# Layer 1's v projection of the gating unit, spread over layer 0's output steps and layer 1's first mixer items

**Trace summary.** How to read it: one execution, slowest core, us unless ns; L and a number is a source line. 1 busy time by engine, 2 the same in 40 slices (tenths; PEclk the granted TensorE clock), 3 DMA queues, 4 the chain that set the end, 5 groups by cost and what they waited for, 6 DMA issues and landing times.

```text
span 1626.7 us, 27903 instructions; the slowest of 8 cores (1618.3 to 1626.7 us)
## 1 busy us (share of the span) xinstructions
PE 1517.3 (93%) x8674; PEld 735.2 (45%) x8674; DVE 876.8 (54%) x1632; ACT 642.4 (39%) x1492; POOL 346.8 (21%) x410
## 2 busy tenths in 40 slices
PE   4788999999899999999877998999999999999997
PEld 1244444555444444444433444445544444444443
DVE  1276575677534343434678756667764344443455
ACT  5173614666431222222556353366653222222244
POOL 0010012555210101000443010255541000100036
PEclk9888999999999999999999999999999999999999
DMA  8944414222918376252975023322277005323057
GB/s 256 219 77 62 60 26 59 46 40 51 153 17 107 42 102 73 44 79 27 228 220 111 2 33 55 41 46 46 50 116 96 1 3 63 39 28 52 1 187 240
DMA packets 157711, 130.11 MB, mean 80 GB/s; under 512 B 63572, under 2 KB 145060, under 8 KB 156544
## 3 DMA queue, kind: packets, MB, share of 16 engines
q0 software_dynamic: 81424, 57.51, 26.8%
q1 hardware_dynamic: 76144, 70.81, 15.9%
HBM read 152.92 MB, written 19.78 MB: 106 GB/s over the span
## 4 chain that ended last, share of the span: by engine, by line
PE 77%; DVE 8%; ACT 5%; issue 4%; DMA 4%; SPq 1%; DVEq 0%; POOL 0%; ACTq 0%; POOLq 0%
PE bank L353 72%; DMA arena<-w_in 2%; DMA arena<-ada_w 1%; DVE arena L1208 1%; PE bank L623 1%; PE bank L625 1%; PE bank L631 1%; DVE arena L1389 1%; DVE arena L1401 1%; DVE arena L1422 1%; DVE arena L1373 1%; ACT arena L819 1%; DVE arena L1286 1%; DVE arena L1139 0%; DVE arena L1409 0%
## 5 line engine op out<-in xcount | busy, mean ns | idle before, releaser
L353 PE MATMUL bank<-arena 128*128 128x512 bf16 (+2 forms) x7456 | 1393.5, 346 | 12.1 <-DVE arena L1040 4.9
L353 PEld LDWEIGHTS bank<-arena 128*128 128x128 bf16 (+1 forms) x7456 | 634.9, 99 | 716.2 <-issue 45.0
L1355 DVE TENSOR_TENSOR arena<-bank,arena 128x512 f32<-128x512 f32 (+1 forms) x240 | 142.8, 598 | 319.8 <-PE bank L353 313.7
L936 ACT ACTIVATE arena<-bank 128x512 f32<-128x512 f32 (+1 forms) x240 | 125.2, 522 | 445.6 <-DVE arena L1362 216.1
L1594 POOL TENSOR_TENSOR arena<-arena 128x1024 f32<-128x1024 f32 (+1 forms) x34 | 85.7, 2521 | 154.9 <-DVE arena L1373 88.3
L1531 POOL TENSOR_SCALAR arena<-arena 128x256 bf16<-128x256 f32 x120 | 108.6, 921 | 38.0 <-DVE arena L1317 37.9
L1258 DVE TENSOR_TENSOR arena<-arena,bank 128x512 bf16<-128x512 bf16 (+1 forms) x80 | 46.1, 593 | 66.8 <-ACT bank L847 66.8
L1462 POOL DMA_DIRECT2D arena<-w_oa x8 | 6.1, 765 | 326.9 <-PE bank L353 319.4
L847 ACT ACTIVATE bank<-bank 128x512 f32<-128x512 f32 (+1 forms) x80 | 39.5, 508 | 72.3 <-PE bank L353 72.3
L1401 DVE SCALAR_TENSOR_TENSOR arena<-bank,arena 128x512 f32<-128x512 f32 (+1 forms) x68 | 47.9, 745 | 34.3 <-ACT arena L983 34.3
L1477 POOL DMA_DIRECT2D arena<-w_in x22 | 19.9, 910 | 211.3 <-PE bank L353 113.1
(11 more groups left out here) (147 smaller groups left out, 1161.2 us busy)
## 6 DMA issues: line engine op xcount, KB each, us to landing
arena<-w_in POOLq DMA_DIRECT2D x22, 1024.0 KB, 15.4
arena<-xin SPq DMA_DIRECT2D x32, 512.0 KB, 11.0
arena<-w_in POOLq DMA_DIRECT2D x24, 512.0 KB, 16.1
arena<-ada_w SPq DMA_DIRECT2D x8, 1024.0 KB, 14.0
arena<-ada_w POOLq DMA_DIRECT2D x8, 1024.0 KB, 16.0
x1s<-arena SPq DMA_DIRECT2D x16, 512.0 KB, 5.0
arena<-x1s SPq DMA_DIRECT2D x16, 512.0 KB, 6.2
y<-arena SPq DMA_DIRECT2D x16, 512.0 KB, 3.7
```

What stands on the lines that cost most here:

```text
L353: ins = pe.matmul(out, lhsT=lhs(k), rhs=rhs(k), start=(k == 0), stop=(k == n - 1))
L936: act.activation(out=gsg[i][:, 0:Wd], in_=banks[bank("M.g", l, dm, bi, i)][:, 0:Wd], func=AF.Sigmoid).then_inc(*ev("act_M", "M.sig", l, dm ...
L1355: dve.tensor_tensor(out=t_, in0=p, in1=gsg[i][:, 0:Wd], op=ALU.mult).then_inc(*ev("dve_M", "M.mul", l, dm, bi, i))
```

**Old kernel.**

| | us |
|---|---|
| time, median of 3 runs | 1630.46 (1629.84 to 1632.56) |
| profiled execution, its own time | 1628.25 |
| its span, slowest core (cores 1618.3 to 1626.7) | 1626.7 |
| TensorE busy | 1517.3 (93%) |
| VectorE busy | 876.8 (54%) |
| ScalarE busy | 642.4 (39%) |
| GpSimd busy | 346.8 (21%) |

**Reference program.**

```python
def sgu_mixer(u, v, norm_g, w_s, b_s):          # branch B, 128-token chunks
    vn = layernorm(v, norm_g)
    vr = vn.reshape(B, nc, L, SGU_GROUPS, SGU_GW)
    wm = jnp.tril(w_s[:, :L, :L])
    s = jnp.einsum('gij,bnjgc->bnigc', wm, vr) + bias
    return u * s.reshape(B, T, D_B), vn         # vn of the sample rows is an output

def mixer_layer(x, c, pool_hist, gla_state, pos0, lp):   # two layers of this
    h = rmsnorm(x, pre_g) * (1.0 + scale) + shift
    a, g_a, u, v_b, g_b, q, k, v_c, g_c, z_lr, g_m = split_cols(h @ w_in)
    y_a, new_hist = pool_mixer(a, pool_hist, pos0, pool_w, pool_scale)   # A
    y_a = y_a * jax.nn.silu(g_a)
    y_b, v_rows = sgu_mixer(u, v_b, sgu_g, sgu_w, sgu_b)                 # B
    y_b = y_b * jax.nn.silu(g_b)
    ...                                                                  # C: gated linear attention
    m = sum of sigmoid(gm_i) * branch_i
    out = m @ w_out
    x = x + gate * rmsnorm(out, post_g)
```

**Change tried.** In layer 1 the v projection of tile t is issued in output step t+9 (`VLAG`), behind that step's output projection; those steps now reach to 25, the last nine or so inside stage A. Its statistics run at the end of VectorE's step n for tile n-9. The reciprocal root is no longer ScalarE's logarithm and exponential but a power on GpSimd, behind that step's residual addition. VectorE's small product and ScalarE's scaled copy of the tile stand at the head of the step after. The same GpSimd power serves the norms of output steps 17 to 19; the ones before keep ScalarE. The rows go to where branch B's results will stand (`ycat`, groups 4 to 7; tile 16 elsewhere) instead of `vnb`, in both layers. The residual tiles move in SBUF, the last two blocks of stage A are taken in turn by group (`AITEMS`), the sample rows' output is made in step 26 rather than behind B's first item, and the weights of layer 1 take other places and moments.

```diff
+        VLAG = 9
+        def vrows(t, g0, g1):
+            R = TILES[t][1]
+            if t == 16:
+                return vn16[0:R, g0 * 128:g1 * 128].rearrange("p (g c) -> p g c", c=128)
+            return ycat[0:R, 4 + g0:4 + g1, t * 128:t * 128 + 128]
-        AORD = (0, 1, 2, 4, 3)
+        AITEMS = [(bi, g) for bi in range(3) for g in range(4)] + [(bi, g) for g in range(4) for bi in (4, 3)]
...
# weight_plan, layer 1
-    w(1, "a", 5 * K8, K8, ("C.full.q", 0, 19))
+    w(1, "vb", 5 * K8, K8, ("C.full.q", 0, 19))
-    w(1, "ga", 2 * K8, K8, ("M.full.p", 0, 7, 4, 2))
-    w(1, "vb", 3 * K8, K8, ("M.full.p", 0, 7, 4, 2))
-    w(1, "u", 4 * K8, K8, ("M.full.p", 0, 7, 4, 2))
+    w(1, "a", 2 * K8, K8, ("M.full.p", 0, 7, 4, 2), ("O.full", 0, 6, 1))
+    w(1, "ga", 3 * K8, K8, ("O.full", 0, 8, 1))
+    w(1, "u", 4 * K8, K8, ("O.full", 0, 11, 1))
...
# pe_A, act_A, dve_A: layer 0's output steps inside stage A
-                    if l == 1 and it < 5:
+                    if l == 1 and it < 9:        # 11 on ScalarE, VectorE, GpSimd
                         pe_Ostep(pe, 0, NTILE + it)
...
+        def pe_V(pe, l, t):
+            c0, R = TILES[t]
+            if t == 0:
+                pe.wait_ge(*at("w", l, "vb"))
+            if l == 1 and (t % 4 == 0):
+                pe.wait_ge(*at("P0.hT", 1, min(t + 3, 16)))
+            b = fill(pe, "main", ("B.v", l, t), ("B.vn", l, t) if t < 16 else ("B.vs", l))
+            mm8(pe, banks[b][0:R, :], lambda k: hT[:, k, c0:c0 + R], lambda k: W[l, "vb"][:, k, :]).then_inc(
+                *ev("pe_B", "B.full.v", l, t))
...
         def pe_B(pe, l):
-            for t in range(NTILE):
+            for t in range(NTILE if l == 0 else 0):
+                pe_V(pe, l, t)
...
# pe_Ostep, at its end
+            if l == 0 and 0 <= n - VLAG < NTILE:
+                pe_V(pe, 1, n - VLAG)
...
+        def act_vn(act, l, t):
+            R = TILES[t][1]
+            st = stB[t % 3]
+            act.wait_ge(*at("B.nmr", l, t))
+            act.activation(out=vrows(t, 0, 4), in_=banks[bank("B.v", l, t)][0:R, :].rearrange("p (g c) -> p g c", c=128),
+                           func=AF.Identity, scale=st[0:R, 8:9], bias=st[0:R, 9:10]).then_inc(*ev("act_B", "B.vn", l, t))
...
# act_Ostep, at its head
+            if l == 0 and 0 <= n - VLAG - 1 < NTILE:
+                act_vn(act, 1, n - VLAG - 1)
-            if has_o or has_x:
+            if (n < NTILE or l == 1) and (has_o or has_x):      # the Ln and Exp of the step
...
+        def dve_vstat(dve, l, t):
+            R = TILES[t][1]
+            st = stB[t % 3]
+            dve.wait_ge(*at("B.full.v", l, t))
+            if t >= 3:
+                dve.wait_ge(*at("B.vn", l, t - 3))
+            dve.bn_stats(out=st[0:R, 0:6], in_=banks[bank("B.v", l, t)][0:R, :]).then_inc(*ev("dve_B", "B.bn", l, t))
+            dve.wait_ge(*at("B.bn", l, t))
+            dve.bn_aggr(out=st[0:R, 6:8], in_=st[0:R, 0:6]).then_inc(*ev("dve_B", "B.var", l, t))
+        def dve_vnmr(dve, l, t):
+            R = TILES[t][1]
+            st = stB[t % 3]
+            dve.wait_ge(*at("B.rstd", l, t))
+            dve.scalar_tensor_tensor(out=st[0:R, 9:10], in0=st[0:R, 6:7], scalar=-1.0, in1=st[0:R, 8:9],
+                                     op0=ALU.mult, op1=ALU.mult).then_inc(*ev("dve_B", "B.nmr", l, t))
...
# dve_Ostep, at its head
+            if l == 0 and 0 <= n - VLAG - 1 < NTILE:
+                dve_vnmr(dve, 1, n - VLAG - 1)
+            if l == 0 and n == VLAG + 17:
+                dve_vrows(dve, 1)
...
# dve_Ostep, at its end
+            if l == 0 and 0 <= n - VLAG < NTILE:
+                dve_vstat(dve, 1, n - VLAG)
...
+        def pool_pow(pool, out, ms, key):
+            pool.tensor_scalar(out=out, in0=ms, scalar1=EPS, scalar2=None, op0=ALU.add).then_inc(*ev("pool_O", "eps", *key))
+            pool.wait_ge(*at("eps", *key))
+            pool.tensor_tensor(out=out, in0=out, in1=mhalf[0:out.shape[0], :].broadcast_to(list(out.shape)),
+                               op=ALU.pow).then_inc(*ev("pool_O", *key))
+        def pool_Ostep(pool, l, n):
+            t, tx, tv = n - 1, n - 3, n - VLAG
+            st = stO[n % 6]
+            if l == 0 and NTILE <= n < NTILE + 3:
...
+                pool_pow(pool, st[:, d], st[:, d], ("O.rstd", 0, n))
+            if 0 <= t < NTILE:
+                R = TILES[t][1]
+                pool.wait_ge(*at("O.t", l, t, 1))
+                pool.wait_ge(*at("O.x", l, t))
+                pool.tensor_tensor(out=xo[t % NXO][0:R, :], in0=xo[t % NXO][0:R, :], in1=tO[t % 2][0:R, :],
+                                   op=ALU.add).then_inc(*ev("pool_O", "O.add", l, t))
+            if l == 0 and 0 <= tv < NTILE:
+                R = TILES[tv][1]
+                pool.wait_ge(*at("B.var", 1, tv))
+                pool_pow(pool, stB[tv % 3][0:R, 8:9], stB[tv % 3][0:R, 7:8], ("B.rstd", 1, tv))
```

More of the change, by code:

```diff
@@ L255, in emit_program @@
         hrow = r([16, 512], F32)
-        orow = r([16, 512], F32)
+        orow = [r([16, 512], F32) for _ in range(2)]
         r = Region(arena, MT_O, CO_O)
-        vnb = r([128, 17, 512], BF16)
-        vs = r([128, 512], F32)
         ssb = [r([128, 512], F32) for _ in range(2)]
@@ L265, in emit_program @@
         r = Region(arena, SC_O, EX_O)
+        r = Region(arena, SC_O + 7360, EX_O)
         stB = [r([128, 16], F32) for _ in range(3)]
+        vs = r([128, 512], F32)
+        vn16 = Region(arena, EX_O + 8192, ARENA_B)([128, 512], BF16)
+        mhalf = rc([128, 1], F32)
         r = Region(arena, MT_O, CO_O)
@@ L297, in emit_program @@
         tM = [r([128, 512], F32) for _ in range(2)]
-        r = Region(arena, YC_O + 4 * NT * 2, MT_O)
         NXO = 9
-        xo = [r([128, 1024], F32) for _ in range(NXO)]
+        r = Region(arena, YC_O, YC_O + 4 * NT * 2)
+        xo = [r([128, 1024], F32) for _ in range(4)]
+        r = Region(arena, YC_O + 8 * NT * 2, MT_O)
+        xo += [r([128, 1024], F32) for _ in range(NXO - 4)]
         tO = [r([128, 1024], F32) for _ in range(2)]
@@ L481, in pe_A @@
                     continue
-                bi, g = AORD[it // 4], it % 4
+                bi, g = AITEMS[it]
                 c0, Wd, tl = BLOCKS[bi]
@@ L550, in pe_B @@
                     *ev("pe_B", "B.full.u", l, it))
+                if l == 1 and it == 0:
+                    pe_A_y(pe, l, 18)
                 if g == 0:
@@ L555, in pe_B @@
                     R = TILES[t][1]
-                    ins = pe.matmul(banks[b][:, i * 128:i * 128 + R], lhsT=vnb[0:R, t, gs], rhs=WT[0:R, g, 0:R],
+                    ins = pe.matmul(banks[b][:, i * 128:i * 128 + R], lhsT=vrows(t, g, g + 1)[:, 0, :], rhs=WT[0:R, g, 0:R],
                                     start=True, stop=True)
                 ins.then_inc(*ev("pe_B", "B.full.s", l, it))
+                if l == 1 and it == 0:
+                    pe_A_y(pe, l, 19)
                 b = fill(pe, "main", ("B.g", l, it), ("B.silu", l, it))
@@ L781, in act_A @@
                     continue
-                bi, g = AORD[it // 4], it % 4
+                bi, g = AITEMS[it]
                 c0, Wd, tl = BLOCKS[bi]
                 if s == 0:
-                    if l == 1 and it < 5:
+                    if l == 1 and it < 11:
                         act_Ostep(act, 0, NTILE + it)
@@ L803, in act_A @@
                     act.wait_ge(*at("A.full.o", l, bi))
-                    if bi == 3:
-                        act.wait_ge(*at("A.pool", l, 4))
-                    act.activation(out=orow[0:15, :], in_=banks[bank("A.o", l, bi)][0:15, :], func=AF.Copy).then_inc(
+                    act.activation(out=orow[bi - 3][0:15, :], in_=banks[bank("A.o", l, bi)][0:15, :], func=AF.Copy).then_inc(
                         *ev("act_A", "A.orow", l, bi))
+        def act_vn(act, l, t):
[4 more added lines that the diff above has]
+                           func=AF.Identity, scale=st[0:R, 8:9], bias=st[0:R, 9:10]).then_inc(*ev("act_B", "B.vn", l, t))
         def act_B(act, l):
@@ L811, in act_B @@
             act.wait_ge(*at("A.y", l, 19))
+            if l == 0:
+                act.wait_ge(*at("P0.xn", 0, 15))
+                act.wait_ge(*at("P0.sq", 0, 15))
             for _, s, t in steps(NTILE, (1, 0)):
-                if s is None:
+                if s is None or l == 1:
                     continue
@@ L824, in act_B @@
                 else:
[L825 to L828, removed]
+                    act_vn(act, l, t)
+            act.wait_ge(*at("A.full.o", l, 4))
             for it in range(20):
@@ L863, in act_C @@
             act.wait_ge(*at("B.y", l, 19))
+            act.wait_ge(*at("A.pool", l, 3))
             act.wait_ge(*at("B.sgu", l))
@@ L948, in act_Ostep @@
             has_o, has_x = 0 <= t < NTILE, l == 0 and 0 <= tx < NTILE
-            if n >= 7:
+            if l == 0 and 0 <= n - VLAG - 1 < NTILE:
+                act_vn(act, 1, n - VLAG - 1)
+            if 7 <= n < 7 + NTILE:
```

(71 more changed lines are left out.)

11 lines of the change are left out of this document (3 added, 8 removed).

**Predicted.** TensorE was taken to bound the whole span, but VectorE and ScalarE's loop the output steps where the change acts; 34 + 17 - 36 = +15 us gave 1645 us, range 1622 to 1660, slower by over 0.2% at 0.72.

**After the run.** The kernel now needs 0.98% more time.

The changed kernel takes 1645.4 us (median of 4 runs, 1644.08 to 1646.25) against 1630.15 us before (4 runs, 1629.59 to 1632.56): ratio 1.0098, 95% interval 1.0086 to 1.0111, some 15 us slower.

The account below looks back on a forecast made before the run.

Parts of the forecast that it names:

- The chain's length: From output step 10, a closed chain from addition through power, product, copy and squares to scalings: some 9.8 us a step.
- Eight steps at about 4.3 us more, 34 us: Output steps 10 to 17: the closed chain makes each about 4.3 us longer than 5.8 us or less, 34 us together.
- Steps 18 to 25 bound by TensorE, 17 us: Output steps in stage A: TensorE sets the pace; projections add 14 us and friction perhaps 3 us.
- friction: Output steps 18 to 25, in stage A: perhaps 3 us on top of the projections' 14 us.
- 36 us given back: Stage B's 17 v tiles 29.8 us, the sample rows' bank wait 3.45, the interleaved small block and its clock 3: about 36 removed.
- The other side: Output steps of about 7 us, by shorter power and addition or engines further ahead: about 1622 us; faster by over 0.2%: 0.2.
- a loop of VectorE and ScalarE: Output steps from 834.0 to 868.8 us before the change: this loop, not TensorE, sets the pace of 5.8 us a step.

**Why the prediction was right, and where a step of it missed.**

**The main cause.** The kernel got slower, from 1630.15 to 1645.4 us, because the changed output steps of layer 0 run through a closed chain over three engines: the scalings of an output tile on VectorE, GpSimd's residual addition, the power for a v tile behind it in GpSimd's queue, the small product on VectorE, ScalarE's copy of the v tile at the head of its step, and only then the squares, logarithm and exponential that the next scalings wait for. In the changed kernel's trace that chain takes 9.69 us with each link starting where the last one ended, against 5.2 us for a plain step before (plain: without the modulation of a block of layer 1's input, which falls in two of the seven steps 10 to 16). With ScalarE's copy moved from the head of its step to the end, and nothing else, a plain step took 6.6 us and the kernel 1617.0 us instead of 1645.4, some 11 us less than the 1628.2 us of the kernel before on that chip. As this takes no work away, the order and not the amount of work sets the time. TensorE's work is ruled out from the other side as well: with the v matmuls of eight steps issued twice the kernel still took 1646.0 us.

**The chain's length: right.** The prediction summed it to some 9.8 us from the lengths of its links (its terms come to 9.9); 9.69 us were measured. Its parts were off both ways. The power, a guess of 0.8 us with its handovers, was epsilon 0.22, power 0.57 and some 0.3 of handovers, and the copy was 0.78 us, not 0.6; but the two squares with their reads took 1.35 us, not 1.6, and the small product 0.16, not 0.3.

**Eight steps at about 4.3 us more, 34 us: right in sum, the single steps only on average.** From the start of step 10 to that of step 18 the changed kernel's lag behind the kernel before grew from 0.6 to 35.8 us, by 35.2. The prediction set the length of a plain step, 9.8 us, against 5.8 us or less, the mean of six steps with two modulations in it, and took 4.3 for the difference. Of the plain steps, 10 and 13 grew by 4.1 us, 11, 14 and 15 by some 4.5 (5.2 to 9.7), and 17, whose own reciprocal roots come from GpSimd too, by 5.5; those with a modulation grew by some 4.1 (6.7 to 10.9).

**Steps 18 to 25 bound by TensorE, 17 us: this step missed in part.** It holds from step 21 on. Steps 18 to 20 lag another 10.9 us (from 35.8 to 46.7). Three projections of 8 matmuls at 0.216 us explain 5.2 of them. Another 3.5 are matmuls at the lower granted clock (0.75 and 0.76 on average in steps 18 and 20), which began behind waits at the heads of the steps. The last 2.2 are a longer wait of TensorE at the head of step 20, 2.7 us instead of 0.5, for a residual tile whose reciprocal root now comes from GpSimd; no run takes this apart. The five steps behind took 2.2 us of it back, because the v matmuls filled waits of 1.4 and 0.6 us of the kernel before. Steps 18 to 25 came to 17.4 us more: the eight projections are the 14 us forecast, and that friction came to about the 3 us allowed is luck, as it is 5.7 us in three steps less 2.2 in five.

**36 us given back: right.** By TensorE's timelines, between the tenth item of stage A and the ninth chunk product of stage B the kernel before took 103.3 us and the changed one 66.4, so 36.9 us less: the 17 projections, the 3.45 us wait for a bank and the interleaved small block. With 35.2 and 17.4 us more this makes 15.7 us, beside 15.25 us between the medians and 15 us forecast.

**The other side.** The prediction named steps of about 7 us and 1622 us as the way to a faster kernel, by shorter links or engines running ahead. Neither happened in the changed kernel, but what it said of the price of a step was sound: with ScalarE's copy at the end of its step, plain steps of 6.6 us gave 1617.0 us.

**What the prediction did not see** is why the steps before took 5.2 us. It called that a loop of VectorE and ScalarE. The addition was in it already: in the kernel before, VectorE's sum of two squares, 128x1, took 2.19 us in this step, from its timeline (L1594 is the addition, L1389 the sum):

```profile
856.13 2.66 POOL L1594 TENSOR_TENSOR arena<-arena 128x1024 f32<-128x1024 f32 x1 [2.93 <-DVE arena L1401]
...
856.62 2.19 DVE L1389 TENSOR_TENSOR arena<-arena 128x1 f32<-128x1 f32 x1
```

It ended at 858.81 us, the addition at 858.79, and the logarithm, which starts at 858.96 us, waited for it. In the changed kernel's step the same sum takes 0.16 us, as the addition is long over when it starts; this relief is lost in the longer chain. That the sum is held by the addition is read from this trace and from what the small product did in its place (below); no run changed it in the kernel before.

**What to carry to other kernels.**

When work is spread into a software-pipelined step, write down, for each engine, what stands ahead of what in its queue, and follow it once round: an instruction that waits for a later stage of the same step, put ahead of one that the next step needs, joins two chains that had nothing to do with each other. A filler's waits belong behind the step's own work: here one instruction moved on ScalarE, from the head of its step to the end, turned 15 us of loss into 11 us of gain, and the small product moved on VectorE as well, to where GpSimd's addition was over, brought 1611.2 us. And a wait removed on paper is not removed if another one takes its place: with the same product moved a few instructions further, to where the addition had just begun, the kernel was back at 1631.9 us. Look at the length of tiny instructions beside a long GpSimd one.

**What the runs showed of the hardware.**

- While GpSimd adds two 128x1024 f32 tensors in SBUF, a VectorE instruction with two input tensors from SBUF is held until the addition ends, even one of 128x1: the small product took 2.30 us behind the residual scaling and 2.22 us with the power ahead of the addition, and the sum of squares 2.19 us in the kernel before, against 0.16 us alone. With one SBUF input and a per-row scalar the product took 0.21 us in the same place; scalings with one input from PSUM and one from SBUF never took over 0.753 us, and statistics of a PSUM bank took 0.69 us during an addition as elsewhere. The Trainium skill, "SBUF — State Buffer", section "Who interferes with whom", states that a VectorE instruction with two SBUF inputs contends with a GpSimd instruction that reads SBUF and that the one that comes second waits for the whole of the first, while one with at most one such input outside the two-port modes does not contend; all of these rows agree. A single SBUF input was not always enough: two TENSOR_SCALAR of 128x128 f32 that began during an addition took 2.38 us instead of 0.27; whether they ran in a two-port mode no row shows.
- The profile books this wait as busy time of the VectorE instruction, with no idle time before it and no releaser. A chain of waits read from semaphores alone doesn't show it; the length of a tiny group does (the sum of squares between 834 and 869 us of the kernel before: 271 ns at least, 1400 in the median, 2297 at most).
- TensorE's granted clock was 0.85 on average in the changed kernel's steps 10 to 16 and 0.98 when the v matmuls were doubled there, with the same length of step and the same waits of some 2.2 us at the heads of plain steps. In the changed kernel 8 matmuls behind a wait of 3.38 us took 3.52 us, that is 0.44 us each, with a granted clock of 0.50 from 859.8 to 863.2 us (the lower level, 1.2 GHz), against 0.22 us at 2.4 GHz. As the other engines' chain set the steps, the clock cost nothing in steps 10 to 16.
- GpSimd's power of 128x1 took 0.57 us and its addition of a constant 0.22 us.
